# The expert results are multiplied by the gate row as they leave PSUM

**Profile.** How to read it: one execution, slowest core, us unless ns; L and a number is a source line. 1 busy time by engine, 2 the same in 40 slices (tenths; PEclk the granted TensorE clock), 3 DMA queues, 4 the chain that set the end, 5 groups by cost and what they waited for, 6 DMA issues and landing times. The chain is left out here.

```text
span 5002.1 us, 75983 instructions
## 1 busy us (share of the span) xinstructions
PE 4544.4 (91%) x25973; PEld 3776.1 (75%) x25973; DVE 3310.6 (66%) x5272; ACT 2464.5 (49%) x3056; POOL 1192.3 (24%) x921
## 2 busy tenths in 40 slices
PE   6999998889999897999967999999999987999995
PEld 4887877777877875877745878888877866788774
DVE  6653667676776567777777626677756436877776
ACT  3223555564233315777743225655633222777774
POOL 3650004400000013333334620043000001333333
PEclk8999999999999998999988999999999998999998
DMA  5645234264554566999995635253556345999998
GB/s 188 206 120 122 65 87 104 100 185 139 209 201 168 207 210 262 397 397 397 397 357 169 199 113 117 63 124 97 136 191 217 113 167 174 388 397 397 397 397 330
DMA packets 581798, 1088.92 MB, mean 218 GB/s; under 512 B 111876, under 2 KB 265380, under 8 KB 578552
## 3 DMA queue, kind: packets, MB, share of 16 engines
q1 hardware_dynamic: 531952, 919.40, 54.8%
q0 software_dynamic: 36272, 119.42, 6.6%
q10 hardware_dynamic: 13400, 47.85, 2.4%
HBM read 903.12 MB, written 183.43 MB: 217 GB/s over the span
## 5 line engine op out<-in xcount | busy, mean ns | idle before, releaser
L1800 PE MATMUL merge_acc<-ahead_wide,merge_w_split 128*128 128x512 f32 (+1 forms) x2880 | 638.7, 377 | 20.5 <-DMA ahead_wide<-hT 14.9
L1800 PEld LDWEIGHTS merge_acc<-ahead_wide,merge_w_split 128*128 128x128 f32 x2880 | 505.4, 190 | 128.6 <-issue 18.7
L648 PE MATMUL project_proj_acc<-ahead_wide,project_hT 128*128 128x512 f32 x2280 | 562.1, 399 | 3.0 <-DVE ahead_wide L471 1.7
L2502 DVE TENSOR_TENSOR experts_w_gate<-experts_raw_gate,experts_w_gate 128x2048 fp32r<-128x2048 f32 x146 | 363.4, 2495 | 295.8 <-ACT experts_w_gate L2398 295.8
L648 PEld LDWEIGHTS project_proj_acc<-ahead_wide,project_hT 128*128 128x128 f32 x2280 | 426.1, 191 | 94.0 <-DVE project_hT L501 4.6
L2377 POOL TENSOR_TENSOR experts_w_down<-experts_raw_down,experts_w_down 128x2048 fp32r<-128x2048 f32 x73 | 355.9, 4876 | 512.5 <-ACT experts_w_down L2398 512.5
L2549 PE MATMUL experts_gate_acc<-experts_w_gate,experts_rowsT 128*128 128x512 f32 x1752 | 432.2, 403 | 13.2 <-DVE experts_rowsT L2507 6.9
L964 DVE TENSOR_REDUCE attend_stat<-attend_scores 128x1 f32<-128x1280 f32 (+2 forms) x288 | 305.7, 1061 | 205.9 <-PE attend_scores L865 202.2
L2563 PE MATMUL experts_result_acc<-experts_w_down,experts_hiddenT 128*128 128x512 f32 x1752 | 430.1, 401 | 12.2 <-DVE experts_w_down L2502 12.2
L2549 PE MATMUL experts_up_acc<-experts_w_up,experts_rowsT 128*128 128x512 f32 x1752 | 420.6, 395 | 0.0
L2549 PEld LDWEIGHTS experts_gate_acc<-experts_w_gate,experts_rowsT 128*128 128x128 f32 x1752 | 327.0, 190 | 101.5 <-issue 22.0
(11 more groups left out here) (257 smaller groups left out, 8298.5 us busy)
## 6 DMA issues: line engine op xcount, KB each, us to landing
experts_raw_gate<-in_w_exp_gate_dram SPq DMA_DIRECT2D x146, 1024.0 KB, 13.8
experts_raw_up<-in_w_exp_up_dram SPq DMA_DIRECT2D x146, 1024.0 KB, 12.8
experts_raw_down<-in_w_exp_down_dram SPq DMA_DIRECT2D x146, 1024.0 KB, 11.4
ahead_rows<-in_w_merge_dram SPq DMA_DIRECT2D x120, 768.0 KB, 6.4
merge_mod_w_ada<-in_w_ada_rows_dram POOLq DMA_DIRECT2D x80, 512.0 KB, 3.7
qk<-project_staged SPq DMA_DIRECT2D x74, 512.0 KB, 3.4
ye<-ahead_rows ACTq DMA_DIRECT2D x73, 512.0 KB, 6.3
attend_keys<-qk SPq DMA_DIRECT2D x96, 320.0 KB, 5.6
```

The source lines that it names most:

```text
L648: m = pe.matmul(acc[g % 2][:, :], hT[:, a, q * KP + k, t * P:(t + 1) * P], w_split[n % SLOTS][:, c, k, :], start=(q == 0 and i == 0 and k ...
L1800: m = pe.matmul(acc[:, b, 0:w], w_split[b][:, a, k, :], hT[:, x, k, 0:w], start=(i == 0 and k == 0), stop=(i == 2 and k == KD - 1))
L2502: dve.tensor_tensor(w[n][:, 1, half, :], raw[n][:, half, :], w[n][:, 0, half, :].bitcast(F32), ALU.subtract).then_inc(w_lo[n].sem, 1)
```

**Starting point.**

| | us |
|---|---|
| median of three runs | 5008.48 (5007.08 to 5009.58) |
| the profiled execution | 5003.68 |
| its span in the profile | 5002.1 |
| TensorE (PE) busy | 4544.4 (91%) |
| VectorE (DVE) busy | 3310.6 (66%) |
| ScalarE (ACT) busy | 2464.5 (49%) |
| GpSimd (POOL) busy | 1192.3 (24%) |
| DMA, mean over the span | 218 GB/s |
| jobs of layer 0, about | 1927 to 2585 |
| `combine` of layer 0, first gather to last add | 2589 to 2633 |
| jobs of layer 1, about | 4246 to 4957 |
| `combine` of layer 1, first gather to last add | 4961 to 4998 |

**Task.**

```python
f = hier_moe(tokens, ...)          # top-1 group of 4, top-2 of its 8 experts, SwiGLU of width 512
x = x + mod[:, 5] * f[: n * length].reshape(n, length, d)
if need_ctx:                       # layer 0 alone
    ctx = ctx + cmod[5] * f[n * length:].reshape(n, c_len, d)
# in hier_moe, for the rows xs of every expert:
y = ragged_dot(silu(ragged_dot(xs, w_gate)) * ragged_dot(xs, w_up), w_down)
f = segment_sum(y * w[:, None], tok)                     # two experts for each token
```

**Patch.** ScalarE's copy of the result out of PSUM is taken out of `run_experts`. VectorE does it in its place, as a multiplication by the gate row, at the end of its body behind the split of the down weights. In layer 1 all rows have the same gate. In layer 0 a row may be a latent or a context token: GpSimd copies the token numbers of each job aside, and VectorE compares them with 1024, forms `gate + is_context * (context gate - gate)` in the result's tile and multiplies the result by it. ScalarE still issues the store, one body later. The gate rows (1 MB as they lie in SBUF) are loaded ahead of the second job's weights; before, they were loaded behind the last weights. VectorE's routing arithmetic (`result_rows`, `weights`) stands ahead of the last job's result. `combine` has two instructions of VectorE a tile in place of three, and none of ScalarE.

```diff
@@ -1905,7 +1905,7 @@
             with ExitStack() as inner:
-                combine(nc, io, scr, l, nq, st, inner, r.row_of, r.weight, gate, gate_in, x1, x1_in, out)
+                combine(nc, io, scr, l, nq, st, inner, r.row_of, r.weight, x1, x1_in, out)
 
@@ -2283,7 +2283,12 @@
     y_out = st.dma("result_stored")
+    CONTEXT = nq > NL
+    row_token, of_context = sb("row_token", [P, MAX_JOBS]), sb("of_context", [P, 1])
+    kind_read, gate_diff, gate_picked = (st.event(n) for n in ("kind_read", "gate_difference", "gate_picked"))
+    kind_known = st.event("kind_known")
     taken, ended = st.event("pool_waits_taken"), st.event("result_waits_taken")
+    gate_taken = st.event("gate_waits_taken")
     w_hi, w_lo = ([st.event(f"{n}_{p}") for n in ("gate", "up", "down")] for p in ("hi", "lo"))
@@ -2310,7 +2315,8 @@
         body(0, False)
-        with eng.Fori(1, n - 1) as g:
+        body(1, False)
+        with eng.Fori(2, n - 1) as g:
             body(g, False)
@@ -2330,6 +2336,7 @@
                              ).then_inc(raw_in[DOWN][half].sem, 16)
+            mod_rows(scr, l, 5, gate[:, :, :], sp).then_inc(gate_in.sem, 16)
             n_jobs = load_count(sp)
@@ -2346,7 +2353,6 @@
             each_job(sp, n_jobs, body)
-            mod_rows(scr, l, 5, gate[:, :, :], sp).then_inc(gate_in.sem, 16)
             for t in range(nq):
@@ -2357,6 +2363,8 @@
                     pool.wait_ge(x_in.sem, x_in.done(g - 1))
+                    if CONTEXT:
+                        pool.wait_ge(kind_read.sem, kind_read.done(g - 1))
                 if isinstance(g, int):
@@ -2370,6 +2378,8 @@
                 ).then_inc(x_in.sem, 16)
+                if CONTEXT:
+                    pool.tensor_copy(row_token[:, ds(g, 1)], index[:, :]).then_inc(kind_read.sem, 1)
 
@@ -2403,11 +2413,7 @@
 
-            def result(g):
-                act.wait_ge(dm.sem, dm.done(g))
-                if later(g, 1):
-                    act.wait_ge(y_out.sem, y_out.done(g - 1))
-                act.copy(y, acc_y[:, :]).then_inc(yd.sem, 1)
+            def store_result(g):
                 act.wait_ge(yd.sem, yd.done(g))
@@ -2420,8 +2426,8 @@
                     split(UP, g + 1)
-                if later(g, 1):
-                    result(g - 1)
+                if later(g, 2):
+                    store_result(g - 2)
                 act.wait_ge(ht.sem, ht.done(g))
@@ -2430,7 +2436,8 @@
             each_job(act, n_jobs, body)
-            result(n_jobs - 1)
+            store_result(n_jobs - 2)
+            store_result(n_jobs - 1)
             act.wait_ge(y_out.sem, y_out.done(n_jobs - 1))
@@ -2507,6 +2514,23 @@
 
+            def result(g):
+                dve.wait_ge(dm.sem, dm.done(g))
+                if later(g, 1):
+                    dve.wait_ge(y_out.sem, y_out.done(g - 1))
+                row_gate = gate[:, 0, :]
+                if CONTEXT:
+                    dve.wait_ge(kind_read.sem, kind_read.done(g))
+                    take_waits(dve, gate_taken)
+                    dve.tensor_scalar(of_context[:, :], row_token[:, ds(g, 1)], float(NL * P), None, ALU.is_ge
+                                      ).then_inc(kind_known.sem, 1)
+                    dve.wait_ge(kind_known.sem, kind_known.done(g))
+                    dve.scalar_tensor_tensor(out=y, in0=gate[:, 1, :], scalar=of_context[:, 0:1],
+                                             in1=gate[:, 0, :], op0=ALU.mult, op1=ALU.add).then_inc(gate_picked.sem, 1)
+                    dve.wait_ge(gate_picked.sem, gate_picked.done(g))
+                    row_gate = y
+                dve.tensor_tensor(y, acc_y[:, :], row_gate, ALU.mult).then_inc(yd.sem, 1)
+
             def body(g, last):
@@ -2522,14 +2546,21 @@
                 split(DOWN, g)
+                if later(g, 1):
+                    result(g - 1)
             count_jobs()
...
             n_jobs = load_count(dve)
+            dve.wait_ge(gate_in.sem, gate_in.done(0))
+            if CONTEXT:
+                dve.tensor_tensor(gate[:, 1, :], gate[:, 1, :], gate[:, 0, :], ALU.subtract).then_inc(gate_diff.sem, 1)
+                dve.wait_ge(gate_diff.sem, gate_diff.done(0))
             each_job(dve, n_jobs, body)
...
             weights()
+            result(n_jobs - 1)
 
@@ -2590,14 +2621,14 @@
 
-def combine(nc, io, scr, l, nq, st, inner, row_of, weight, gate, gate_in, x1, x1_in, out):
+def combine(nc, io, scr, l, nq, st, inner, row_of, weight, x1, x1_in, out):
 
...
     stored = st.dma("x2_stored")
-    m1, m2, m3, m4 = (st.event(n) for n in ("first_weighted", "second_added", "gated", "x2_ready"))
+    m1, m4 = (st.event(n) for n in ("first_added", "x2_ready"))
 
@@ -2609,26 +2640,18 @@
 
-        @block.scalar
-        def _(act):
-            for t in range(nq):
-                act.wait_ge(y_in[0][t].sem, y_in[0][t].done(0))
-                act.activation(y[0][t][:, :], y[0][t][:, :], ACT.Copy, scale=weight[:, 0, t:t + 1]).then_inc(m1.sem, 1)
-
         @block.vector
         def _(dve):
-            dve.wait_ge(gate_in.sem, gate_in.done(0))
             for t in range(nq):
+                if t % 4 == 0:
+                    dve.wait_ge(x1_in[t // 4].sem, x1_in[t // 4].done(min(4, nq - t) - 1))
+                dve.wait_ge(y_in[0][t].sem, y_in[0][t].done(0))
+                dve.scalar_tensor_tensor(out=y[0][t][:, :], in0=y[0][t][:, :], scalar=weight[:, 0, t:t + 1],
+                                         in1=x1[t], op0=ALU.mult, op1=ALU.add).then_inc(m1.sem, 1)
                 dve.wait_ge(y_in[1][t].sem, y_in[1][t].done(0))
...
                 dve.scalar_tensor_tensor(out=y[0][t][:, :], in0=y[1][t][:, :], scalar=weight[:, 1, t:t + 1],
-                                         in1=y[0][t][:, :], op0=ALU.mult, op1=ALU.add).then_inc(m2.sem, 1)
-                dve.wait_ge(m2.sem, m2.done(t))
-                dve.tensor_tensor(y[0][t][:, :], y[0][t][:, :], gate[:, t // NL, :], ALU.mult).then_inc(m3.sem, 1)
-                dve.wait_ge(m3.sem, m3.done(t))
-                if t % 4 == 0:
-                    dve.wait_ge(x1_in[t // 4].sem, x1_in[t // 4].done(min(4, nq - t) - 1))
-                dve.tensor_tensor(y[0][t][:, :], y[0][t][:, :], x1[t], ALU.add).then_inc(m4.sem, 1)
+                                         in1=y[0][t][:, :], op0=ALU.mult, op1=ALU.add).then_inc(m4.sem, 1)
 
```

**Estimate beforehand.** It took TensorE and the weight stream to bind the experts at 18.5 us a job. VectorE's layer 0 job becoming 21.3 us, at best 20.7, adds about 86 us, the ends net +5: 5099 us, range 5062 to 5116.

**Effect.** Slower: a run takes 1.4% more time than it did.

The changed kernel takes 5079.11 us (median of four, 5069.97 to 5081.18) against 5007.78 us of the kernel before: a ratio of 1.0140 with a 95% interval of 1.0128 to 1.0152, so it is 1.4% slower. The profiled execution has a span of 5079.6 us, 77.5 more than before.

The account below looks back on a forecast made before the run.

Parts of the forecast that it names:

- layer 1, whose result needs only a multiplication out of PSUM: Layer 1's jobs: one added multiplication reading PSUM, some 1.2 us, runs beside GpSimd's subtraction, so nothing is lost.
- layer 0 would lose: Layer 0's jobs: forming the row's gate from two SBUF operands, 1.28 us, waits out GpSimd's 4.80 us subtraction.
- The step that failed: which instruction waits: Layer 0's jobs: GpSimd is ready before VectorE's split ends, so the gate's instruction waits out its subtraction, 4.8 us.
- the gate's instruction would get in ahead of GpSimd: Other side, layer 0: the hole then holds all VectorE's new work, the ends' 4 us a layer remain; 5003 us.
- The period was forecast at 21.3 us, or 20.7 at best: VectorE's layer 0 job: 13.8 + 4.8 + 1.3 + 1.2 + 0.2 = 21.3 us; 20.7 where GpSimd overlaps PSUM reads.
- the term was 86 us: Layer 0's jobs: TensorE's down product waits for VectorE, 2.2 to 2.8 us on 34 jobs, about +86 us.
- 4 us a layer come back: Final sum: one VectorE instruction a tile fewer, but the gathers bind, so about 4 us a layer are regained.
- the gathers bind: Final sum: gathers set the pace; the last first operand is there at 4991.0, the last sum starts at 4994.2.
- The gate rows ahead of the stream: Start of each layer's jobs: the gate's 1 MB costs at most 2.6 us a layer at 397 GB/s.
- The later last result: End of each layer's jobs: the later last result costs 2 us in layer 1 and 7 in layer 0.
- All the ends together: Gate load, later last result and the final sum's gain, taken over both layers: net +5 us.

**Why the prediction was right in its direction and mechanism, and where it missed.**

**The main cause.** The change is slower because, in layer 0, VectorE's job no longer fits into the 18.4 us at which TensorE and the weight stream go, once GpSimd's subtraction holds VectorE up. GpSimd makes `lo` for half of the down weights in 4.6 us, and in that time VectorE's instructions with two SBUF operands stand still. Before, this fell into VectorE's idle time. In the change the down split took 6.50 us in place of 2.29 in 32 of the 35 jobs of layer 0, the period (one job, down product to down product) went from 18.39 to 20.14 us, and 33 periods made 57.8 of the 77.5 us. With the subtraction given to VectorE, which then had 2.3 us more to do in each job, the kernel took 5012.2 us instead of 5079.1 (1.0011 of the kernel before, against 1.0140).

The Trainium skill, "SBUF — State Buffer", section "Who interferes with whom", states that a VectorE instruction with two SBUF inputs contends with a GpSimd instruction that reads SBUF, and one with a single SBUF input outside the two-port modes does not. The traces agree: 6.50 us against 2.29 for the first kind, and 1.21 us for the PSUM-reading multiplication beside a 4.61 us subtraction.

**Both parts are needed.** It was said that layer 1, whose result needs only a multiplication out of PSUM, would lose nothing in its jobs, and that layer 0 would lose because it forms each row's gate from two SBUF operands. Both held. With the row's gate left out in layer 0 the kernel took 5007.9 us, the time of before within the interval, though VectorE still emptied PSUM there and GpSimd still subtracted. The gate's 1.28 us pushes VectorE over; the hold-up of 4.2 us is what it then pays.

**The step that failed: which instruction waits.** It was said that the gate's instruction would stand behind GpSimd's subtraction in every job. The trace shows that at the first result (5.48 us) and at one near the end (5.33 us) alone. In the 32 jobs between, the down split waits, as GpSimd begins ahead of it, and the gate's instruction finds GpSimd done. It was allowed for that the gate's instruction would get in ahead of GpSimd and the whole of VectorE's work would fit; GpSimd came earlier than forecast, not later, and it did not fit. That changes the size: the subtraction's beginning lies beside a read of PSUM. The period was forecast at 21.3 us, or 20.7 at best, and is 20.14; the term was 86 us (2.2 to 2.8 us on 34 jobs) and measured 57.8 (1.75 on 33). Sums of busy times are also too long by themselves: the mean lengths of VectorE's instructions in a steady job of the changed kernel add up to 20.9 us in a period of 20.2, since neighbours overlap in the records (one began at 2315.36 and took 0.68, the next began at 2315.96).

**The final sum.** It was said that 4 us a layer come back, from the last first operand (4991.0) to the last sum (4994.2) plus an instruction. 1.5 and 1.1 us did, and with the final sum changed alone 2.0 and 1.3. The step said that the gathers bind. Before the change VectorE was as close to its limit as they were: in 30 us of layer 0's final sum (a window of the kernel before: bounds, length, busy us of PE, PEld, DVE, ACT and POOL, PEclk, DMA share, GB/s) it was busy 29.45 us, while the DMA engines were 97% busy.

```profile
2600.00:2630.00 30.00, 0.00 (x0) 0.00 (x0) 29.45 (x25) 9.18 (x8) 10.80 (x12) 0.50 0.97 391
```

A tile moves 1.57 MB (two gathers and a store of 0.52 MB each), by this estimate about 4.0 us at those 391 GB/s; VectorE's three instructions took 3.71 us. So the DMA left little to win once one of the three was gone. Timeline of the final sum of layer 1 in the changed kernel (start, length, engine, line, operation; in brackets idle time before and what ended it):

```profile
5045.04 1.63 POOL L2638 DMA_INDIRECT experts_y<-ye,experts_row_of  x1 [0.31 <-issue]
...
5052.34 0.97 POOL L2638 DMA_INDIRECT experts_y<-ye,experts_row_of  x1 [0.30 <-issue]
5053.62 0.94 POOL L2638 DMA_INDIRECT experts_y<-ye,experts_row_of  x1 [0.30 <-issue]
5054.63 1.28 DVE L2653 SCALAR_TENSOR_TENSOR experts_y<-experts_y,experts_weight 128x1024 f32<-128x1024 f32 x1 [2.13 <-DMA experts_y<-ye,experts_row_of]
5054.86 1.86 POOL L2638 DMA_INDIRECT experts_y<-ye,experts_row_of  x1 [0.30 <-issue]
...
5066.58 1.28 DVE L2653 SCALAR_TENSOR_TENSOR experts_y<-experts_y,experts_weight 128x1024 f32<-128x1024 f32 x1 [1.08 <-DMA experts_y<-ye,experts_row_of]
...
5070.11 1.28 DVE L2653 SCALAR_TENSOR_TENSOR experts_y<-experts_y,experts_weight 128x1024 f32<-128x1024 f32 x1 [0.89 <-DMA experts_y<-ye,experts_row_of]
...
5074.20 1.28 DVE L2653 SCALAR_TENSOR_TENSOR experts_y<-experts_y,experts_weight 128x1024 f32<-128x1024 f32 x1 [1.25 <-DMA experts_y<-ye,experts_row_of]
```

The second sum of each of the last three tiles now waits 0.9 to 1.3 us for its gather, and these follow one another by 3.5 and 4.1 us; before the change the second sums followed one another by 3.71.

**The ends.** The gate rows ahead of the stream were priced at 2.6 us a layer at most. The first down product came 3.9 us later in layer 0 and 5.0 in layer 1, of which layer 1 won back 1.8 by its end; with the gate's load left out and ScalarE's copy in place it came 0.2 later at most. That it is the load, and not something else in the first job, wasn't isolated. The later last result was priced at 7 us in layer 0 and 2 in layer 1; measured 9.4 (7.4 and 2.0) and 1.9. All the ends together were forecast at 5 us (the single terms, 2.6 twice, 2 and 7, less 4 twice, make 6.2) and came to 16.5. The step that was missed most there is the final sum, 2.6 us in place of 8.

**The total.** 5099 us forecast, 5079.1 measured. The layer and the cause, GpSimd's subtraction holding up VectorE, were right, the instruction held up was not; the forecast was 86 us for the jobs of layer 0 and 5 for the ends, and the two traces differ by 57.8 and 16.5. The other 3.2 us lie ahead of the first job, where the change has nothing; that point lay between 1927.3 and 1931.4 us in the five profiled executions.

**What to carry to other kernels.**

Before work is put into an engine's idle time, ask what another engine does in that time that this engine can't do beside it; VectorE's idle 4.16 us were GpSimd's, for anything with two SBUF operands. Count a held-up instruction as a fixed block of the loop: idle 4.2 us minus work of 2.6 us looked like room, and the loop grew by 1.75. An offload to GpSimd whose hold-up falls into VectorE's idle time turns into a loss once VectorE has none: here VectorE did the same half in 2.29 us that GpSimd needed 4.6 us for.

**What the runs showed of the hardware that was not expected.**

GpSimd's indirect gathers are held up too. In the final sum of layer 1 an issue of 0.93 to 0.97 us took up to 1.92 us when it began early in an instruction of VectorE with two SBUF operands, and ended some 0.8 us after that instruction did: in the lines of the final sum above, the one at 5045.04 took 1.63 us, and for another 5054.86 + 1.86 = 5056.72, where VectorE's instruction ended at 5054.63 + 1.28 = 5055.91. The two issues ahead of it, at 5052.34 and 5053.62, began with VectorE near its end or idle and took 0.97 and 0.94. The last gather of layer 1 so began 23.6 us after the first, and 19.1 before the change; whether that costs time isn't shown. In the jobs of layer 0 a gather's issue beside a gate split took up to 3.1 us (2.29 on the mean of 24, and 0.99 before the change), and the copy of 128 token numbers 1.4 us, where it had taken 0.2 in the first jobs.

The order in which the two engines begin can settle into a pattern that keeps itself up: after one late job the hold-up had moved from the gate's instruction to the down split, and it stayed there for 32 jobs. That the late job caused the move is read from the order of the two starts and was not tested.
